# Attention values with v as the loaded operand and probabilities divided before they are turned

### What does this kernel compute?

```python
# branch A, per head (hd = 64)
s = where(mask, q @ k.T * hd ** -0.5, -inf)
m = maximum(max(s), sink)
p = exp(s - m)
denom = sum(p) + exp(sink - m)
y = (p / denom) @ v
# branch B, per head
y = softmax(where(causal, q @ k.T * hd ** -0.5, -inf)) @ v
# both
merged = sum_i sigmoid(h @ W_g_i + b_i) * (y_i @ W_br_i)
```

### Which lines change?

The values product is turned round: v (128 keys x 64) is the loaded operand, the turned probabilities (128 keys x 128 queries) move, and the two heads of a pair write partitions 0 to 63 and 64 to 127 of the bank. The values so come out transposed, and the closing turn of the attention branches goes, with VectorE's scaling in front of it; ScalarE and VectorE read the values bank directly. The division moves: after the exponentials VectorE takes the reciprocals of the pair's two sums and ScalarE multiplies the probabilities in place, before PE turns them. The sink's exponential is no longer a chain of its own: the sink stands in one more column of the scores, and the exponential's accumulated sum takes it in. In slots with a convolution the exponentials move ahead of the tanh.

```diff
-                keys = (t + 1) * P
+                columns = (t + 1) * P + (branch == 0)
                 for i in range(2):
                     h = HEADS * t + head_of(j, i)
-                    s = s_sb[:, n % 2, i * 2 * P:i * 2 * P + keys]
+                    s = s_sb[:, n % 2, i * S_HEAD:i * S_HEAD + columns]
                     ins = act.activation(s, s, ACT.Exp, bias=neg_max[:, branch, h:h + 1], scale=ATT_SCALE,
                                          accum_out=den[:, branch, h:h + 1])
                 ins.then_inc(exp_done.sem, 1)
-                if branch == 0 and j == 3:
-                    act.wait_ge(*sink_arg.at(l, t + 1))
-                    act.activation(sink_e[:], sink_e[:], ACT.Exp).then_inc(sink_exp.sem, 1)
+
+            def scale_probs(l, n):
+                if not 0 <= n < SSD_JOB0:
+                    return
+                keys = (job_of(n)[1] + 1) * P
+                act.wait_ge(*rden_made.at(l, n + 1))
+                for i in range(2):
+                    s = s_sb[:, n % 2, i * S_HEAD:i * S_HEAD + keys]
+                    ins = act.activation(s, s, ACT.Copy, scale=rden[:, n % 2, i:i + 1])
+                ins.then_inc(probs_scaled.sem, 1)
...
                     if u == ACS_SLOT:
                         act.wait_ge(*decay_arg.at(l, 1))
                         act.activation(decay[:], decay[:], ACT.Exp).then_inc(decay_exp.sem, 1)
+                    scale_probs(l, job_at(u - 1))
                     turned_probs(l, job_at(u - 1))
...
                     if w["kind"] == "xbc":
                         hi(l, u + RING)
+                        exps(l, job_at(u))
...
             def job_turn(l, n):
                 branch, t, j = job_of(n)
                 key = ("probsT", n)
-                pe.wait_ge(*exp_done.at(l, n + 1))
+                pe.wait_ge(*probs_scaled.at(l, n + 1))
...
-                    for i in range(2):
-                        hs = slice(head_of(j, i) * HD, (head_of(j, i) + 1) * HD)
-                        for k in range(t + 1):
+                    for k in range(t + 1):
+                        for i in range(2):
+                            hs = slice(head_of(j, i) * HD, (head_of(j, i) + 1) * HD)
                             v = v_a[:, k, (j // 2) * HD:(j // 2 + 1) * HD] if branch == 0 else v_b[:, k, hs]
                             c = (i * (t + 1) + k) * P
-                            ins = pe.matmul(bank(key)[:, hs],
-                                            pT_sb[:, n % 2, c:c + P], v, start=k == 0, stop=k == t)
+                            ins = pe.matmul(bank(key)[i * HD:(i + 1) * HD, j * P:(j + 1) * P], v,
+                                            pT_sb[:, n % 2, c:c + P], start=k == 0, stop=k == t)
                 ins.then_inc(values_done.sem, 1)
...
             def close_turn(l, i):
-                job, branch = CLOSINGS[i][:2]
                 key = ("closeT", i)
-                if branch < 2:
-                    pe.wait_ge(*is_read(l, ("values", job - 3)))
-                else:
-                    pe.wait_ge(*ssd_yn.at(l, i - 3))
+                pe.wait_ge(*ssd_yn.at(l, i - 3))
...
+            def recips(l, n):
+                if not 0 <= n < SSD_JOB0:
+                    return
+                branch, t, j = job_of(n)
+                h = HEADS * t + head_of(j, 0)
+                dve.wait_ge(*exp_done.at(l, n + 1))
+                dve.reciprocal(rden[:, n % 2, :], den[:, branch, h:h + 2]).then_inc(rden_made.sem, 1)
...
-                y3 = y_tok[:].rearrange("p (h d) -> p h d", d=HD)
-                if branch < 2:
-                    key = ("values", job - 3)
-                    src = bank(key).rearrange("p (h d) -> p h d", d=HD)
-                    d = den[:, branch, HEADS * t:HEADS * (t + 1)]
-                    if branch == 0:
-                        dve.wait_ge(*sink_exp.at(l, t + 1))
-                        steps.link(dve.tensor_tensor(d, d, sink_e[:], ALU.add))
-                    steps.link(dve.reciprocal(rden[:], d))
-                    dve.tensor_tensor(y3, src, wide(rden[:], HD), ALU.mult).then_inc(free(key), 1)
-                    return
```

More of the change, by code:

```diff
@@ L182, in job_of @@
     return n // 8, (n % 8) // 4, n % 4
+S_HEAD = SEQ + 4
 def head_of(j, i):
@@ L194 @@
 CLOSE_SLOT = [job_slot(c[0]) + 2 for c in CLOSINGS]
-INNER_CLOSINGS, OUTER_CLOSINGS = (0, 1, 2, 6), (3, 4, 5, 7)
-TURN_SLOT = [s + (3 if i == 1 else 2 if i in INNER_CLOSINGS else 1) for i, s in enumerate(CLOSE_SLOT)]
+ATTENTION_CLOSINGS, INNER_CLOSINGS, OUTER_CLOSINGS = (0, 1, 2, 3), (6,), (4, 5, 7)
+TURN_SLOT = [s + (2 if i in INNER_CLOSINGS else 1) for i, s in enumerate(CLOSE_SLOT)]
 INNER_SLOTS = (ACS_SLOT, BTOK_SLOT, CB_SLOT) + XS_SLOTS + tuple(TURN_SLOT[i] for i in INNER_CLOSINGS)
@@ L382, in trunk @@
         relu_lo = at("relu_lo", [P, 2, 4, SEQ], F32R, r_g + 8192)
-        s_sb = keep("s_sb", [P, 2, 512])
+        s_sb = keep("s_sb", [P, 2, 2 * S_HEAD])
         pT_sb = keep("pT_sb", [P, 2, 512])
@@ L417, in trunk @@
         mark_sb = keep("mark_sb", [P, 17])
-        rden = keep("rden", [P, HEADS])
-        sink_e = keep("sink_e", [P, HEADS])
+        rden = keep("rden", [P, 2, 2])
         sp = keep("sp", [P, 6, TT * SSD_HEADS])
@@ L459, in trunk @@
         values_done = Signal(sem("values_done"), NJOBS)
-        sink_arg = Signal(sem("sink_arg"), 2)
-        sink_exp = Signal(sem("sink_exp"), 2)
+        rden_made, probs_scaled = Signal(sem("rden_made"), SSD_JOB0), Signal(sem("probs_scaled"), SSD_JOB0)
         conv_done = Signal(sem("conv_done"), 6)
@@ L700, in weigh @@
                 i = SSD_GROUPS * c + q // 2
-                s = s_sb[:, n % 2, :].rearrange("p (h k) -> p h k", k=P)
+                s = s_sb[:, n % 2, 0:512].rearrange("p (h k) -> p h k", k=P)
                 pool.tensor_tensor(s, s, cbT[:, i:i + 1, :].to_broadcast([P, 4, P]), ALU.mult)\
@@ L874, in exps @@
                     act.wait_ge(*decays_made.at(l, n - SSD_JOB0 + 1))
-                    act.activation(s_sb[:, n % 2, :], s_sb[:, n % 2, :], ACT.Exp).then_inc(exp_done.sem, 1)
+                    act.activation(s_sb[:, n % 2, 0:512], s_sb[:, n % 2, 0:512], ACT.Exp).then_inc(exp_done.sem, 1)
                     return
                 act.wait_ge(*masked.at(l, n + 1))
-                keys = (t + 1) * P
+                columns = (t + 1) * P + (branch == 0)
                 for i in range(2):
                     h = HEADS * t + head_of(j, i)
-                    s = s_sb[:, n % 2, i * 2 * P:i * 2 * P + keys]
+                    s = s_sb[:, n % 2, i * S_HEAD:i * S_HEAD + columns]
                     ins = act.activation(s, s, ACT.Exp, bias=neg_max[:, branch, h:h + 1], scale=ATT_SCALE,
@@ L884, in exps @@
                 ins.then_inc(exp_done.sem, 1)
-                if branch == 0 and j == 3:
-                    act.wait_ge(*sink_arg.at(l, t + 1))
-                    act.activation(sink_e[:], sink_e[:], ACT.Exp).then_inc(sink_exp.sem, 1)
+            def scale_probs(l, n):
[7 more added lines that the diff above has]
+                ins.then_inc(probs_scaled.sem, 1)
             def close_hi_part(l, i):
                 _, branch, t, g = CLOSINGS[i]
-                src = bank(("closeT", i))
-                act.wait_ge(*is_full(l, ("closeT", i)))
                 if branch < 2:
+                    src = bank(("values", CLOSINGS[i][0] - 3))
+                    act.wait_ge(*values_done.at(l, CLOSINGS[i][0] + 1))
                     dst = (ya_hi, yb_hi)[branch]
@@ L897, in close_hi_part @@
                     return
+                src = bank(("closeT", i))
+                act.wait_ge(*is_full(l, ("closeT", i)))
                 if i == 4:
@@ L977, in _ @@
                         out_of_bank(l, ("btok",), b_tok[:].rearrange("p k n -> p (k n)"), bank(("btok",))[:, 0:SEQ])
-                    for i in INNER_CLOSINGS:
+                    for i in ATTENTION_CLOSINGS + INNER_CLOSINGS:
                         if u == TURN_SLOT[i]:
@@ L1012, in _ @@
                            .then_inc(a_exp.sem, 1)
-                    exps(l, job_at(u))
+                    if w["kind"] != "xbc":
+                        exps(l, job_at(u))
                     if 0 <= h < X_HEADS:
@@ L1083, in operand_ready @@
                 else:
-                    pe.wait_ge(*is_read(l, ("closeT", {"y_swa": 1, "y_moba": 3, "y_ssd": 7}[act])))
+                    pe.wait_ge(*is_read(l, {"y_swa": ("values", 4), "y_moba": ("values", 12),
+                                            "y_ssd": ("closeT", 7)}[act]))
             def unit(l, u, tiles=range(TT)):
@@ L1292, in job_turn @@
                     for k in range(t + 1):
-                        c = (i * (t + 1) + k) * P
-                        ins = pe.transpose(bank(key)[:, c:c + P], s_sb[:, n % 2, i * 2 * P + k * P:i * 2 * P + (k + 1) * P],
-                                           ident[:])
+                        c, c0 = (i * (t + 1) + k) * P, i * S_HEAD + k * P
```

(33 more changed lines are left out.)

### What did one profiled run look like?

The page is one execution under the profiler, slowest core; times in us unless marked ns, Lnnn a source line. Parts: engine busy times, 40 slices in busy tenths (PEclk is TensorE's granted clock), DMA queues, the critical chain, the costliest instruction groups (busy, mean ns, idle before and its releaser), DMA issues.

```text
span 1188.1 us, 18386 instructions
## 1 busy us (share of the span) xinstructions
PE 1170.8 (99%) x7523; PEld 1051.2 (88%) x7523; DVE 777.1 (65%) x1174; ACT 572.9 (48%) x811; POOL 60.6 (5%) x93
## 2 busy tenths in 40 slices
PE   8999999999999999999999999999999999999997
PEld 7988899999998888888889888999989988888886
DVE  6877756877545475665578777579675455766565
ACT  5655444545455355444355545453465444544443
POOL 1000002300000000000000000033000000000000
PEclk9999999999999999999999999999999999999999
DMA  7743425655654455655456444355656443665661
GB/s 238 232 142 125 160 81 178 217 164 181 214 175 142 142 177 189 200 178 191 163 153 205 142 143 139 103 173 190 213 177 209 146 142 107 228 197 177 195 207 41
DMA packets 156428, 201.31 MB, mean 169 GB/s; under 512 B 7168, under 2 KB 111928, under 8 KB 156344
## 3 DMA queue, kind: packets, MB, share of 16 engines
q1 hardware_dynamic: 155616, 199.58, 52.2%
q10 hardware_dynamic: 728, 0.55, 0.1%
HBM read 199.04 MB, written 1.08 MB: 168 GB/s over the span
## 4 chain that ended last, share of the span: by engine, by line
PE 83%; DVE 5%; issue 4%; DMA 4%; ACT 3%; POOL 1%; SPq 0%; DVEq 0%; POOLq 0%; ACTq 0%
PE psum L1138 10%; PE psum L1115 10%; PE psum L1140 10%; PE psum L1139 10%; PE psum L1127 9%; PE psum L1128 9%; PE psum L1129 9%; PE psum L1116 5%; ACT w_hi L751 2%; DMA raw<-in_w_br_ssd_dram 2%; PE psum L1322 2%; PE psum L1283 1%; PE psum L1294 1%; DVE w_lo L1468 1%; PE psum L1344 1%
## 5 line engine op out<-in xcount | busy, mean ns | idle before, releaser
L1468 DVE TENSOR_TENSOR w_lo<-raw,w_hi 128x2048 fp32r<-128x2048 f32 (+1 forms) x182 | 408.9, 2250 | 214.8 <-ACT w_hi L751 214.1
L751 ACT ACTIVATE w_hi<-raw 128x2048 fp32r<-128x2048 f32 (+1 forms) x182 | 341.7, 1879 | 151.7 <-PE psum L1140 109.7
L1127 PE MATMUL psum<-act_both,w_hi 128*128 128x256 f32 x832 | 241.0, 290 | 0.0
L1128 PE MATMUL psum<-act_both,w_hi 128*128 128x256 f32 x832 | 235.2, 283 | 0.0
L1129 PE MATMUL psum<-act_both,w_lo 128*128 128x256 f32 x832 | 235.2, 283 | 0.0
L1115 PE MATMUL psum<-act_both,w_hi 128*128 128x512 f32 x512 | 181.8, 399 | 0.0
L1127 PEld LDWEIGHTS psum<-act_both,w_hi 128*128 128x128 f32 x832 | 159.3, 191 | 1.1 <-issue 0.5
L1128 PEld LDWEIGHTS psum<-act_both,w_hi 128*128 128x128 f32 x832 | 159.4, 192 | 0.6 <-issue 0.5
L1129 PEld LDWEIGHTS psum<-act_both,w_lo 128*128 128x128 f32 x832 | 159.2, 191 | 0.0
L1116 PE MATMUL psum<-act_both,w_lo 128*128 128x256 f32 x512 | 143.7, 281 | 0.0
L1115 PEld LDWEIGHTS psum<-act_both,w_hi 128*128 128x128 f32 x512 | 96.1, 188 | 24.3 <-DVE act_both L1497 0.7
(11 more groups left out here) (262 smaller groups left out, 1962.5 us busy)
## 6 DMA issues: line engine op xcount, KB each, us to landing
raw<-in_w_in_dram SPq DMA_DIRECT2D x34, 1024.0 KB, 5.2
raw<-in_w_up_dram SPq DMA_DIRECT2D x32, 1024.0 KB, 5.3
raw<-in_w_down_dram SPq DMA_DIRECT2D x32, 1024.0 KB, 5.0
raw<-in_w_gate_dram SPq DMA_DIRECT2D x24, 1024.0 KB, 7.1
raw<-in_w_ckv_dram SPq DMA_DIRECT2D x16, 1024.0 KB, 5.3
raw<-in_w_br_ssd_dram SPq DMA_DIRECT2D x8, 1024.0 KB, 10.0
raw<-in_w_mix_out_dram SPq DMA_DIRECT2D x8, 1024.0 KB, 5.5
raw<-in_w_cq_dram SPq DMA_DIRECT2D x8, 1024.0 KB, 5.2
```

The costliest lines, as they stand in the source:

```text
L751: act.activation(w_hi[:, slot, 0:n], raw[:, slot, 0:n], ACT.Copy).then_inc(hi_ready.sem, 1)
L1127: pe.matmul(dst, m_hi[:, k, cs], a_hi[:, k, :], start=k == 0, stop=False)
L1128: pe.matmul(dst, m_hi[:, k, cs], a_lo[:, k, :], start=False, stop=False)
L1468: dve.tensor_tensor(w_lo[:, slot, 0:n], raw[:, slot, 0:n], w_hi[:, slot, 0:n].bitcast(F32), ALU.subtract).then_inc(lo_ready.sem, 1)
```

### What were the times without the change?

| what | value |
|---|---|
| time, median of 3 runs (lowest to highest) | 1190.48 us (1189.8 to 1191.99) |
| profiled execution: its own time, its span | 1189.82 us, 1188.1 us |
| PE busy, share of the span | 1170.8 us, 99% |
| PE weight loads busy | 1051.2 us, 88% |
| VectorE busy | 777.1 us, 65% |
| ScalarE busy | 572.9 us, 48% |
| PE values matmuls L1322 (v_a and v_b), 192 instructions | 12.5 + 12.5 us busy, 266 ns each |
| PE closing transposes L1335 (attention and SSD), 64 | 9.7 us busy, 274 ns each |
| PE idle in front of the turning L1294 | 1.5 us |
| granted TensorE clock, mean | 0.997 |

### What was predicted before the run?

TensorE was taken as the bound (matmuls cover 99% of the span, chain of waits 83% PE). Groups +4, entering +2, closing turns -3.3, division's waits +1 us, stated sum +3: 1193 us, 8 in 10 between 1183 and 1200.

### What happened to the run time?

Run time stayed within half a per cent, up by 0.26%.

The kernel after took 1193.21 us (median of 13 runs, 1191.41 to 1195.43) against 1190.19 us before (13 runs, 1188.32 to 1192.12): ratio 1.0026, 95% interval 1.0017 to 1.0035, so about 3 us slower. Its profiled execution took 1191.41 us with a span of 1189.7 us; it is the fastest of the 13.

A forecast was written before the change was run, and what follows sets the result against it.

The forecast's parts named there:

- PE's size of the values groups: Values products in column halves: first-tile group from 0.37 to 0.61 us, second-tile from 0.81 to about 0.80, about +4 us.
- entering the halves: PE switching into column halves for a values group may add up to 0.1 us each time, +2 us.
- Modes and their drain: On PE, column halves were assumed to behave like the score products' row halves: they overlap, but leaving them drains PE.
- Closing turns: Eight closing turns of four transposes on PE go, each about 0.41 us net: -3.3 us.
- Waits for the probabilities: Reciprocal and two ScalarE copies per job before the turn; most slots have room, convolution slots little: +1 us in all.
- The way to the other side: Column halves overlap without the drain, groups need about 0.2 and 0.4 us, time about 1179 us; chance of faster 0.30.

### Why the time came out as predicted, and which terms did not

The main cause of the loss is the place of the reciprocals in VectorE's queue, together with the values bank that now stays taken until a low part is written. Moving the reciprocals behind work that does not need them, with nothing else changed, took the kernel from 1193.21 to 1189.45 us, below the 1190.64 us that the kernel before took beside it.

The prediction said 1193 us, slower by 3, and 1193.21 was measured. The figure was right by luck: two wrong terms cancelled, one about 6 us too high and one about 5 us too low. (The terms as written add up to +3.7 us, not to the +3 stated.)

By a slot I mean the gap between two weight units in which PE does attention work; there are 18 a layer. Two of them matter. In the token slot VectorE writes the convolved tokens (xdt, xd_sb). In the last convolution slot VectorE is busy with the last of the layer's six convolutions. One row of the kernel before belongs to the first point below:

```profile
122.82 0.68 DVE L1895 TENSOR_TENSOR xd_sb<-psum,cols 128x512 f32<-128x512 f32 x1
```

- **PE's size of the values groups: wrong.** I took the distance behind the score products as the price of a group in halves, 0.61 us for four instructions and about 0.80 for eight, which made +4 us, and +2 us for entering the halves. Measured are 0.37 and 0.59 us, against 0.37 and 0.81 before, and 0.09 us for each entering (the turning to the values takes 0.37 instead of 0.28 us, or 0.59 instead of 0.50). Worked out: 32 x 0.09 = +2.9 us for entering, where +2 was near; 16 x 0.01 and 16 x -0.22 for the groups, so -3.4 us instead of +4. Together -0.5 instead of +6. The mistake was in the choice of rows. The slot at 123.04 us is one where the turning comes late: it starts at 123.65, 0.15 us after VectorE has written xd_sb (kernel before), and the turning that waits for xd_sb by its bracket in the kernel after starts 0.15 us after it too. The slot at 98.48 us is long in one layer only, with 0.17 us more there than elsewhere. Undisturbed, four score instructions of 128 columns take 0.42 us (113.33 to 113.75 us in the kernel after) and four of 256 take 0.63. With these the same sum gives 16 x 0.05 and 16 x -0.18, about -2 us instead of +4. I read a wait as a price of the mode. The bracket on the second slot's turning, 0.47 us put down to issue, named no releaser and should have warned me.
- **Modes and their drain.** The Trainium skill (TensorEngine Tiling (Array Packing), Key Properties) says that changing the tiling mode drains TensorE, and that different tiles load and multiply in parallel. The traces fit both, though they show no drain as such: instructions of a values group start in pairs 6 ns apart, entering costs 0.09 us, and the last pair stands 0.20 us before the next unit where pairs are 0.109 us apart, so leaving costs about 0.1 us.
- **Closing turns: right.** Forecast -3.3 us for eight, measured -3.5.
- **Waits for the probabilities: wrong in size and in kind.** I priced the division's new links at +1 us, where the convolution slots leave little room. Added waits of PE came to about 5.9 us (3.0 a layer: 1.2 in the token slot, 1.3 in the last convolution slot, under 0.2 in each of three others). I had followed the chain from exponentials through reciprocal and scaling to PE. But most of the time was not lost along that chain: a reciprocal of 0.17 us made VectorE stand for the exponentials, and everything behind it in its queue came 0.8 to 0.9 us later, up to a bank that PE wanted. With the reciprocals moved and the scaling left in place, 3.8 us came back. Neither part does it alone: the last convolution slot changed by -0.06 us with the division in front alone, by +0.27 with the new values product alone, and by +1.21 with both. Of the values bank, which is read in place now, I had priced nothing; in the last convolution slot its last reader stands behind the convolution.
- **The sum.** Groups and entering -0.5, closings -3.5, waits +5.9 give +1.9 us. Behind each of the 32 values groups the first distance between two unit matmuls is about 0.02 us longer too, 0.6 in all. In the two profiles the stretch from the first attention slot to the end of the attention jobs and their closing turns grew by 1.1 us in the first layer and 1.2 us in the second, 2.3 in all. The stretch between the layers' attention was 0.6 us longer too: PE waited 1.3 instead of 0.9 us there for VectorE's y_tok, and 0.5 instead of 0.3 for its act_both. It was longer by 0.4 to 2.2 us in all four other kernels that were run; why VectorE is later there, no run says. The 2.2 is of a profile whose mean granted clock was 0.89 from 250 to 265 us, where the others have 1.00.
- **Profiles and medians.** The stretches named come to 2.9 us, against 3.0 between the medians. The spans of the two profiles differ by 1.6 us only, and the clock accounts for the rest: from 10 to 15 us the kernel before had a mean granted clock of 0.66 (3.4 us of it at the lower level, 1.2 GHz) and the kernel after 1.00, and it came to its first attention slot 1.25 us sooner.
- **The way to the other side.** For a faster kernel I named 1179 us, if halves overlap without a drain and groups take 0.2 and 0.4 us. By their starts they overlap, with a cost of about 0.1 us at either end, and the groups take 0.37 and 0.59; without the division the kernel took 1189.83 us. A first-tile group gained nothing and pays 0.09 us for entering; only the second-tile groups, with eight instructions, gained.

### What carries over to other kernels?

A short instruction that waits for another engine costs its queue the whole wait: here a reciprocal of 0.17 us held VectorE for 0.9 us. Put it behind the work that does not need its operand, and look at what stands behind it, not only at who waits for its result. When a copy out of a bank is dropped and the bank is read later instead, the bank is held for longer, and any delay on the reader's engine becomes a delay of the next writer. To price a group from a neighbour's rows, take the same distance from several slots: a wait does not always show in the bracket.

### What did the runs show of the hardware?

- Column halves of PE: products of 128 x 64 weights with 128 moving fp32 columns start in pairs, mostly 5 to 14 ns apart, and the pairs repeat every 109 ns (160 ns from the first to the second), with the heads in turn or one after the other in the program. Entering from transposes and leaving to full-width matmuls cost about 0.1 us each.
- Before, with 128 x 128 weights and 64 moving fp32 columns, instructions followed each other 112 ns apart, as did the loads. The full-width transposes, with 128 moving columns, followed each other 109 ns apart, so 64 columns went no faster than 128.
- Two parts of one change that cost little alone cost more together: the gaps between units that hold attention work grew by 1.8 us over both layers with the division in front alone, by 1.1 us with the new values product alone, and by 5.3 us with both.
